# Thirteen of 64 modulation pieces multiplied in full fp32, without high and low parts

## What was changed

Thirteen pieces of mod0 (`DIRECT`: 10, 13, 18, 21, 26, 29, 34, 37, 42, 45, 50, 53, 58) are no longer split. ACT and DVE skip them. PE waits for their landing (`raw_in`) and multiplies straight from the raw slot: two matmuls in plain fp32 with the two columns of `cvec` (the unsplit vectors) as stationary operand, into rows 0 and 1 of the same bank, instead of four fp32r matmuls. Their slot of `raw` is refilled when PE has eaten them. The counts that others wait for (`splits`) leave the thirteen out; after the stage every wait on `lo_split` and `hi_split` is lower by thirteen, which moves nothing there.

```diff
--- before.py
+++ after.py
@@ -60,6 +60,17 @@
 
 A_AFTER = {20: 0, 28: 1, 36: 2, 44: 3, 52: 4, 60: 5}
 BANK_AFTER = {24 + 8 * j + 2 * t: (j, t) for j in range(5) for t in range(4)}
+
+
+DIRECT = [q for q in range(10, LAST - LEAD) if q % 8 in (2, 5)]
+
+
+def splits(p):
+
+    if isinstance(p, int) and p < LAST:
+        return p + 1 - sum(d <= p for d in DIRECT)
+    return p + 1 - len(DIRECT)
+
 
 LINKS = {'pool_ret': 1, 'act_in0_conv': 7, 'act_in0_ret': 7, 'act_out0': 4, 'act_in1_conv': 0, 'act_in1_ret': 0, 'act_sb': 8, 'act_dil': 8, 'act_ffn_up': 0, 'act_gate': 0, 'dve_mod0': 0, 'dve_in0_conv': 11, 'dve_in0_ret': 14, 'dve_out0': 0, 'dve_mod1': 0, 'dve_in1_conv': 6, 'dve_in1_ret': 6, 'dve_sb': 8, 'dve_dil': 10, 'dve_ffn_up': 0, 'dve_gate': 2, 'pe_mod0': 0, 'pe_in0_conv': 0, 'pe_in0_ret': 0, 'pe_out0': 0, 'pe_mod1': 0, 'pe_in1_conv': 0, 'pe_in1_ret': 0, 'pe_sb': 0, 'pe_dil': 0, 'pe_ffn_up': 0, 'pe_gate': 0}
 
@@ -424,7 +435,11 @@
                     n = BASE[name] // SLOTS + group
                     if not (isinstance(n, int) and n == 0):
 
-                        sp.wait_ge(lo_split, SLOTS * n + slot - SLOTS + 1)
+                        before = SLOTS * n + slot - SLOTS
+                        if isinstance(before, int) and before in DIRECT:
+                            sp.wait_ge(eaten, before + 1)
+                        else:
+                            sp.wait_ge(lo_split, splits(before))
                     sp.dma_start(raw[:, slot, 0:w], a["w_" + name][SLOTS * group + slot, :, :]).then_inc(raw_in[slot], 16)
                     if name == "mod0":
                         for p, j in list(A_AFTER.items()) + [(LAST - 1, 6), (LAST - 1, 7)]:
@@ -566,7 +581,7 @@
 
             def split(p, slot):
 
-                if isinstance(p, int) and p >= PIECES:
+                if isinstance(p, int) and (p >= PIECES or p in DIRECT):
                     return
                 act.wait_ge(raw_in[slot], 16 * ((p - slot) // SLOTS) + 16 if isinstance(p, int) else 4 * (p - slot) + 16)
                 if not (isinstance(p, int) and p < SLOTS):
@@ -970,9 +985,9 @@
 
             def split(p, slot):
 
-                if isinstance(p, int) and p >= PIECES:
+                if isinstance(p, int) and (p >= PIECES or p in DIRECT):
                     return
-                dve.wait_ge(hi_split, p + 1)
+                dve.wait_ge(hi_split, splits(p))
                 V.tensor_tensor(out=w_lo[:, slot, :], in0=raw[:, slot, :], in1=w_hi[:, slot, :].bitcast(F32), op=ALU.subtract).then_inc(lo_split, 1)
 
             def phase(name, head, epi, last=False):
@@ -1530,7 +1545,7 @@
                     back = 1 if paired[name] and not (isinstance(c, int) and c == 0) else 0
                     pe.wait_ge(free_d, done_d[name] + c - back)
                     pe.wait_ge(free_a, (done_a[name] + c - back) if name in by_act else done_a[name])
-                pe.wait_ge(lo_split, BASE[name] + c * per + k + 1)
+                pe.wait_ge(lo_split, splits(BASE[name] + c * per + k))
                 if name == "gate" and k == 8:
 
                     for t in range(2):
@@ -1803,9 +1818,15 @@
                 i, k = q // 8, q % 8
                 if k == 0 and i > 1:
                     pe.wait_ge(s["md_d"], i - 1)
-                pe.wait_ge(lo_split, q + 1)
+                if q in DIRECT:
+                    pe.wait_ge(raw_in[q % SLOTS], 16 * (q // SLOTS) + 16)
+                else:
+                    pe.wait_ge(lo_split, splits(q))
                 for j in range(2):
                     kt = 2 * k + j
+                    if q in DIRECT:
+                        ins = mm(aux[i % 2][0:2, :], cvec[:, 2 * kt:2 * kt + 2], raw[:, q % SLOTS, j * 512:(j + 1) * 512], start=False, stop=(kt == KT - 1))
+                        continue
                     for w_part in (w_hi, w_lo):
                         ins = mm(aux[i % 2][:, :], c_parts[:, 4 * kt:4 * kt + P], w_part[:, q % SLOTS, j * 512:(j + 1) * 512],
                                  start=(kt == 0 and w_part is w_hi), stop=(kt == KT - 1 and w_part is w_lo))
```

## What the kernel has to compute

```
shift, scale, gate = jnp.split(jax.nn.silu(c) @ w_mod + b_mod, 3, axis=-1)
hx = _rmsnorm(x, norm_w) * (1 + scale[:, None]) + shift[:, None]
a_h, a_b, a_c, a_z, q, k, v, r_z = _split_in(hx @ w_in)
mod_c = jax.nn.silu(c_ctx) @ w_mod[:, :n_mod * d] + b_mod[:n_mod * d]
```

## Baseline

| | |
|---|---|
| runs | 3059.22, 3054.39, 3055.43 us |
| the profiled execution | 3056.86 us, its span 3055.1 us |
| PE busy | 2957.2 us (97%) |
| DVE busy | 1851.8 us (61%) |
| ACT busy | 1370.5 us (45%) |
| mean granted TensorE clock | 0.99 |

### One profiled run, no edit

One profiled execution on the slowest core, in us unless ns is written; L12 is line 12 of the kernel. 1 busy time (PEld: TensorE's weight loads), 2 busy tenths in 40 slices (PEclk: granted clock), 3 DMA queues, 4 the chain that ended last, 5 costly groups with the idle time before them and its releaser, 6 DMA issues.

```text
span 3055.1 us, 41978 instructions
## 1 busy us (share of the span) xinstructions
PE 2957.2 (97%) x14737; PEld 2483.0 (81%) x14737; DVE 1851.8 (61%) x2339; ACT 1370.5 (45%) x1906; POOL 133.2 (4%) x130
## 2 busy tenths in 40 slices
PE   6899999999999999999999999999999999999999
PEld 4678887788877779988888899997788888878877
DVE  6878878878885246654445677665544445444454
ACT  6632222333342235444445477765544444434353
POOL 0000000200110000010011000000000000000000
PEclk8999999999999999999999999999999999999999
DMA  7855555344454325643334555555455555556645
GB/s 282 298 185 192 179 178 187 135 168 156 157 178 181 96 90 166 192 145 110 103 110 133 161 172 158 152 164 165 159 186 184 181 184 185 184 190 189 187 155 165
DMA packets 144267, 514.98 MB, mean 169 GB/s; under 512 B 16240, under 2 KB 16288, under 8 KB 142256
## 3 DMA queue, kind: packets, MB, share of 16 engines
q1 hardware_dynamic: 141264, 495.01, 50.0%
q0 software_dynamic: 2912, 18.74, 1.6%
HBM read 511.55 MB, written 2.13 MB: 168 GB/s over the span
## 4 chain that ended last, share of the span: by engine, by line
PE 57%; ACT 2%; DVE 2%; issue 2%; ACTq 0%; DVEq 0%
PE main L1565 47%; PE main L1558 6%; PE aux L1520 1%; ACT w_hi L574 1%; PE aux L1696 0%; PE aux L1687 0%; PE aux L1540 0%; DVE w_lo L976 0%; DVE h_lo L1097 0%; ACT L797 0%; PE aux L1747 0%; PE main L1634 0%; ACT h_hi L683 0%; DVE act_lo L1079 0%; PE aux L1731 0%
## 5 line engine op out<-in xcount | busy, mean ns | idle before, releaser
L976 DVE TENSOR_TENSOR w_lo<-raw,w_hi 128x1024 fp32r<-128x1024 f32 x836 | 1039.1, 1246 | 874.6 <-ACT w_hi L574 864.0
L574 ACT ACTIVATE w_hi<-raw 128x1024 fp32r<-128x1024 f32 x836 | 880.1, 1058 | 1289.3 <-PE main L1565 965.5
L1565 PE MATMUL main<-w_hi,h_hi 128*128 128x512 f32 (+1 forms) x1472 | 561.8, 382 | 6.4 <-DVE h_lo L1220 3.1
L1565 PE MATMUL main<-w_hi,act_hi 128*128 128x512 f32 (+1 forms) x1408 | 539.0, 383 | 16.9 <-DVE u L1169 7.3
L1565 PE MATMUL main<-w_hi,h_lo 128*128 128x512 f32 (+1 forms) x1472 | 552.6, 375 | 0.0
L1565 PE MATMUL main<-w_lo,h_hi 128*128 128x512 f32 (+1 forms) x1472 | 552.3, 375 | 0.0
L1565 PE MATMUL main<-w_hi,act_lo 128*128 128x512 f32 (+1 forms) x1408 | 529.8, 376 | 0.0
L1565 PE MATMUL main<-w_lo,act_hi 128*128 128x512 f32 (+1 forms) x1408 | 529.5, 376 | 0.0
L1038 DVE SCALAR_TENSOR_TENSOR gates<-gates,cvec 128x512 f32<-128x512 f32 x450 | 325.5, 762 | 7.9 <-DMA gates<-in_w_side 3.1
L1558 PE MATMUL main<-act_hi,w_hi 128*128 128x256 f32 (+1 forms) x960 | 321.7, 335 | 3.7 <-DVE act_lo L1079 2.7
L1565 PEld LDWEIGHTS main<-w_hi,act_hi 128*128 128x128 f32 x1408 | 266.4, 189 | 72.0 <-issue 9.1
(11 more groups left out here) (269 smaller groups left out, 2516.5 us busy)
## 6 DMA issues: line engine op xcount, KB each, us to landing
raw<-in_w_ffn_up SPq DMA_DIRECT2D x176, 512.0 KB, 3.5
gates<-in_w_side SPq DMA_DIRECT2D x128, 512.0 KB, 3.5
raw<-in_w_in_ret SPq DMA_DIRECT2D x128, 512.0 KB, 4.1
raw<-in_w_in_conv SPq DMA_DIRECT2D x120, 512.0 KB, 4.3
raw<-in_w_out SPq DMA_DIRECT2D x96, 512.0 KB, 3.7
raw<-in_w_ffn_down SPq DMA_DIRECT2D x88, 512.0 KB, 4.2
raw<-in_w_mod SPq DMA_DIRECT2D x64, 512.0 KB, 4.6
raw<-in_w_sb SPq DMA_DIRECT2D x64, 384.0 KB, 3.1
```

The source lines that it names most:

```text
L574: A(w_hi[:, slot, :], raw[:, slot, :], ACT.Copy).then_inc(hi_split, 1)
L976: V.tensor_tensor(out=w_lo[:, slot, :], in0=raw[:, slot, :], in1=w_hi[:, slot, :].bitcast(F32), op=ALU.subtract).then_inc(lo_split, 1)
L1565: ins = mm(bank[:, c0:c1], x, w_part[:, slot, j * n + c0:j * n + c1], start=(k == 0 and j == 0 and i == 0), stop=(k == (7 if name == "gate ...
```

## Expected

A four-slot ring of landing, ACT and DVE bounds the stage; early gain, PE's direct pieces and refill waits put piece 63 at 152.1 against 150.46, 1.6 us more: 3057.0 us, range 3049.0 to 3067.0.

## Measured

The kernel needs nearly the same time, 0.13% more.

The changed kernel takes 3059.99 us, the median of 20 runs; the kernel before, with 20 runs, 3055.45 us. The ratio is 1.0013, 95% interval [1.0007, 1.0019]: 4.0 us slower (2.1 to 5.8), which is less than the 0.2% called "no change" in the prediction, and lies in its range. The forecast of 1.6 us more had the sign and not the size.

The account below looks back on a forecast made before the run.

Parts of the forecast that it names:

- What bounds the kernel: Mod0 stage: four slots pass landing, ACT and DVE before SP refetches, near 7 us for four pieces; PE only follows.
- The early gain of 2.4 us: Before the banks: without split 13 the reciprocal starts 2.1 us earlier, and piece 24 is split at 67.2 against 69.63.
- PE's price of a direct piece: On PE: two plain-fp32 matmuls take 1.72 us, 0.79 more than a split piece; bounds 0.93 and 3.44.
- The pass of eight pieces: Banked part: PE's 9.44, 0.16, landing 4.6 and 2.4 in series give 16.6 us; an affine step adds 1.2.
- The landing: Fetches into raw: 4.6 us each, six of them in the sum; bounds 3.4 (-5.6 us) and 5.8 (+8.8 us).
- the long landings: Rival: SP, held at a direct piece, releases several fetches together, landing in 5.8 us; +8.8, 3064.2 us; chance 0.24.
- nor the short ones: Rival of short landings: PE's waits thin out fetches, each landing like the lone 3.4 us one; -5.6, 3049.8; chance 0.13.
- The free ring: Rival: DVE and ACT were the brake, PE gates no refill, all periods take 14.6 us; -8.6, 3046.8; chance 0.11.
- The clock: Rival: two-column matmuls let TensorE drop from 2.4 to 1.2 GHz; 35 us more, 3092; chance 0.05.
- The signs: Named evidence: SP waits for PE at 13 fetches, piece 24 split 2 us earlier, lead gone by 40, periods 16.5 to 18.
- handed on whole: End of the mod0 stage: what piece 63 gains or loses on PE passes whole to the total, forecast 1.6 us more.

Follow-up runs that it names:

- the doubled piece: Changed kernel with each direct piece's two matmuls issued twice; 1.0070 [1.0055, 1.0086] against the kernel before, last matmul of piece 63 starting at 168.19.

## Looking back

### Why the prediction was right or wrong, point by point

- **What bounds the kernel** (a ring, its pace set by landing, ACT and DVE together): right for the long periods, where two more slots give most of their 7.6 us with not one instruction saved. In the short ones DVE's own work comes first, which the prediction had as one of three resources close to full.
- **The early gain of 2.4 us** failed. It said that without the split of 13 the reciprocal starts earlier and the rest follows. ACT's and DVE's timelines of the changed kernel:

```profile
45.90 1.06 ACT L589 ACTIVATE w_hi<-raw 128x1024 fp32r<-128x1024 f32 x1 [3.51 <-DMA raw<-in_w_mod]
```

```profile
42.42 3.35 DVE L1415 RECIPROCAL dtmp<-zr 128x512 f32<-128x512 f32 x1 [0.78 <-ACT zr L903]
...
46.99 1.23 DVE L991 TENSOR_TENSOR w_lo<-raw,w_hi 128x1024 fp32r<-128x1024 f32 x1 [0.99 <-ACT w_hi L589]
```

  The reciprocal did start 1.5 us earlier (42.42 against 43.92), but piece 14 was not there. Its fetch waits for direct 10, and PE, behind its sums of squares, reaches that late: SP issued it at 42.33 and not at the end of a split.

```profile
42.33 1.28 SPq L443 DMA_DIRECT2D raw<-in_w_mod  x3
```

  I had applied the new wait to the banked part and forgotten it here. The split of 24 is 0.1 us earlier, not 2.4; with 10 split again the lead came in the traces, though not in the runs.
- **PE's price of a direct piece**, 1.72: right. Four records, 1.80 from start to the next piece; a stationary operand of two columns is no cheaper.

```profile
54.94 1.88 PE L1828 MATMUL aux<-raw,cvec 128*2 128x512 f32 x4
56.74 0.50 PE L1831 MATMUL aux<-w_hi,c_parts 128*128 128x512 f32 x1
```

- **The pass of eight pieces**, 16.6 us and 17.8 with an affine step: right to about 1 us. The direct pieces 29, 37, 45 and 53 on PE's timeline:

```profile
81.62 1.88 PE L1828 MATMUL aux<-raw,cvec 128*2 128x512 f32 x4
...
97.47 1.88 PE L1828 MATMUL aux<-raw,cvec 128*2 128x512 f32 x4
...
114.63 1.88 PE L1828 MATMUL aux<-raw,cvec 128*2 128x512 f32 x4
...
131.19 1.88 PE L1828 MATMUL aux<-raw,cvec 128*2 128x512 f32 x4
```

  15.9, 17.2 and 16.6 us, together 1.4 less than the sum had. PE's own part of a pass was set too low: 15.0 us there, about 15.5 in the runs in which PE had no gap, so the wait adds less to it than the sum had. Between 24 and 29 it had 10.3 us (67.2 to 77.5) and 12.1 were measured, with part of them at the lower clock; after 53 it had 23.6 and 23.0 were measured. With the early gain missing, 1.6 + 2.3 + 1.8 - 1.4 - 0.6 = 3.7, that of the trace. Misses of 4.1 and of -2.0 us partly cancel, so part of the forecast's nearness is luck, and a range of 18 us asked little.
- **The landing** of 4.6 us, the term I called decisive: 4.7, so the long landings did not come, nor the short ones. In the stretch from 60 to 150 us:

```profile
raw<-in_w_mod SPq DMA_DIRECT2D x40, 512.0 KB, 4.7
a_raw<-in_w_first SPq DMA_DIRECT2D x7, 512.0 KB, 6.2
```

  The Trainium skill (DMA: Bandwidth & Descriptors, Anatomy of one DMA — SWDGE (gpsimd) path) fits a fixed 2.0 us plus bytes over 436 GB/s to transfers that GpSimd issues, by which 512 KB take an estimated 3.2 us. The fetches here are issued by SP; the one that went out alone, with 3.4 us, is near that, the stage's median is not.
- **The free ring** did not happen. The reason that I gave against it, PE's own work, was right and too small (15.5 us and not 15.0). It was not the only one: with PE's part nearly removed the short periods still took 15.1 us, with the wait in them and the mean clock at 0.89 and 0.90.
- **The clock** was 1.00 in the changed kernel from 74 us to the end of the stage:

```profile
74.00:154.00 80.00, 74.69 (x290) 46.17 (x289) 54.39 (x69) 45.67 (x52) 0.00 (x0) 1.00 0.80 280
```

- **The signs.** SP waited for PE at 13 fetches, up to 8.8 us, as named. The lead at piece 24 did not come, and the periods, 16.3 to 18.5 us, are near the 16.5 to 18 named. That piece 63's loss is handed on whole can be seen where it is large: the doubled piece ends the stage 14.2 us later than the change, and the medians of the runs are 14.3 us apart (3074.26 and 3059.99).

### What to carry to other kernels

Where transfers, two splitting engines and a consumer share a ring, ask how long a slot is held, from fetch to release, beside how busy each engine is: two more slots were worth 7.6 us here. Taking work off the busiest helper engine showed no gain, but it was never tried without a price: with four slots the new wait came with it, and with six PE was full. A step that lets the last consumer read the landing buffer moves the release behind everything that consumer does in order; if it has to be, it belongs into slots of its own. And a new wait has to be followed at every place where it was put, also in the quiet stretch before the one that is being worked out.

### What was not expected of the hardware

A plain-fp32 matmul with two stationary columns gives records of the same length (0.59 us) as those with 128, at the same distance. Eight pieces took 14.5 to 14.7 us in so many kernels that it looked like the limit of the transfers. With six slots and two of the eight not split they took 12.4 us, and the transfers ran at 335 GB/s instead of 292.
